# A decoder layer on eight cores: loads spread over later steps, another opening, rope queries on 128 partitions, first picks in two halves

## The diff under test

```diff
@@ opening, sync
-            def x_load(n):
-                sp.dma_start(x[:, n], io["xT"][n * P:(n + 1) * P, :]).then_inc(x_ld[n // 2], 16)
+            def x_load(pair):
+                rows = io["xT"][2 * pair * P:2 * (pair + 1) * P, :].rearrange("(n p) t -> p n t", p=P)
+                sp.dma_start(x[:, 2 * pair:2 * pair + 2], rows).then_inc(x_ld[pair], 16)
...
-            for n in range(2):
-                x_load(n)
-            w_load(0)
-            for n in range(2, KT):
-                x_load(n)
+            x_load(0)
+            for half in range(2):
+                part_ = slice(half * KT // 2, (half + 1) * KT // 2)
+                sp.dma_start(ring[0][:, part_], io["w_in"][0][:, part_]).then_inc(w_first_ld[half], 16)
+                x_load(1 + half)
+            x_load(3)
@@ sync, beside the inverse
+            sp.wait_ge(mla_dve, MLA_DVE["kpe"])
+            for i in range(1, PAIRS):
+                sp.dma_start(kpe[QUARTER[i]], kpe[rope]).then_inc(kpe_spread, 16)
...
-            paced_gate_load(2, GR)
-            paced_gate_load(3, GR + 2)
+            paced_gate_load(2, 7)
+            paced_gate_load(3, 9)
             sp.wait_ge(k_done, PAIRS)
             sp.wait_ge(v_done, TT)
-            paced_gate_load(4, 2 * GR)
+            paced_gate_load(4, 11)
             sp.wait_ge(mla_pe, MLA_PE["qpe_up"])
-            paced_gate_load(5, 2 * GR + 2)
-            sp.wait_ge(x_done, 3 * GR)
+            paced_gate_load(5, 13)
+            sp.wait_ge(x_done, 15)
...
-            paced_gate_load(6, 3 * GR + 1)
-            sp.wait_ge(x_done, 3 * GR + 3)
-            sp.dma_start(k.x_own, io["x_own"]).then_inc(up_ld, 16)
-            paced_gate_load(7, 4 * GR + 1)
+            paced_gate_load(6, 16)
+            paced_gate_load(7, 18)
@@ tensor, opening
+            pe.wait_ge(warm_ready, 1)
+            for cols in (T, T, T // 2):
+                pe.matmul(ps[:, 0, 0:cols], warm[:, 0:P], warm[:, 0:cols], start=True, stop=True)
             project_plain(0, range(KT))
...
-            project_plain(1, range(2))
+            project_plain(1, range(1))
...
-            project_plain(1, range(2, KT))
+            project_plain(1, range(1, KT))
@@ tensor, rope queries: head 2i + e at rows 32i, columns e
-                for h in range(HEADS):
+                for e in range(2):
                     for f in range(QT):
-                        last = pe.matmul(ps[rope, 4, h * C:(h + 1) * C], ...
+                        for i in range(PAIRS):
+                            h = 2 * i + e
+                            last = pe.matmul(ps[QUARTER[i], 4, e * C:(e + 1) * C], ...
-                pe.matmul(ps[rope, 5], ones[rope, 0:ROPE], qpe_sq[rope]...
+                pe.wait_ge(rope_ones_ready, 2 + 2 * PAIRS)
+                pe.matmul(ps[:, 5, 0:2 * C], rope_ones, qpe_sq...
-                pe.matmul(ps[rope, 7], k.const("rope_swap")[rope], qpe[rope]...
+                pe.matmul(ps[:, 7, 0:2 * C], swap_all, qpe...
-                if n == 19:
+                if n == 17:
                     qpe_swap()
@@ tensor, scores; score_bank(j) is 4 - 2 * (j % 2)
-                else:
-                    pe.wait_ge(exp_ready, j)
-                pe.matmul(ps[:, 4], q_bd[:, j], K[:, j], start=True, stop=False)
-                pe.matmul(ps[:, 4], qpe[rope, 2 * j:2 * j + 2]..., kpe[rope], start=False, stop=True).then_inc(s_scored, 1)
+                    pe.wait_ge(kpe_spread, 16 * (PAIRS - 1))
+                    pe.wait_ge(tf_out, GR - 1)
+                if j == 2:
+                    pe.wait_ge(exp_ready, j)
+                rope_part = lambda j_, **flags: pe.matmul(ps[:, score_bank(j_)], qpe[QUARTER[j_]]..., kpe[QUARTER[j_]], **flags)
+                if j % 2 == 0:
+                    pe.matmul(ps[:, score_bank(j)], q_bd[:, j], K[:, j], start=True, stop=False)
+                    rope_part(j, start=False, stop=True).then_inc(s_scored, 1)
+                    rope_part(j + 1, start=True, stop=False)
+                else:
+                    pe.matmul(ps[:, score_bank(j)], q_bd[:, j], K[:, j], start=False, stop=True).then_inc(s_scored, 1)
@@ scalar
-                act.wait_ge(x_ld[n // 2], 32)
+                act.wait_ge(x_ld[n // 2], 16)
+                if n % 2 == 0:
+                    act.activation(xw[:, n + 1], x[:, n + 1], ACT.Copy, scale=k.vec("norm1_w", n + 1)).then_inc(xw_odd_ready, 1)
...
-            for n in range(NPL, NPL + NPART - 1):
-                split_hi(n)
             for n in range(KT):
...
+                if n in (2, 4):
+                    split_hi(NPL + n // 2 - 1)
...
+                for i in range(1, PAIRS):
+                    last = act.activation(table[QUARTER[i], own], angle[QUARTER[TT - 1], P - C:], ACT.Sin)
@@ vector
+            dve.memset(warm, 0.0).then_inc(warm_ready, 1)
-            dve.wait_ge(vec_ld, 16 * (1 + TT))
+            dve.wait_ge(vec_ld, 16)
...
-                if n in (14, 17):
...
+                if n == 14:
                     dve.wait_ge(mla_act, MLA_ACT["qpe_sd"])
+                    link(dve.reciprocal(qpe_sd[:, :], qpe_sd[:, :]))
+                    dve.scalar_tensor_tensor(qpe[:, :], qpe[:, :], k.vec("qn_pe_w"), qpe_sd[:, :], ...
-                if n == 20:
+                if n == 19:
...
@@ gpsimd, after the level masks
+            pool.memset(rope_ones, 0.0) ... pool.memset(swap_all, 0.0) ...
+            for n, rows in enumerate(QUARTER):
+                pool.memset(rope_ones[rows, rows], 1.0).then_inc(rope_ones_ready, 1)
+                pool.tensor_copy(swap_all[rows, rows], k.const("rope_swap")[rows]).then_inc(rope_ones_ready, 1)
@@ phase_peer, vector; rows_of(l, first, n) is the index arithmetic for n picks, both sides in one instruction
+                    best_of([(cand, best, best_i, cand_rest)], slice(0, 2))
+                    rows_of(l, 0, TOPK // 2)
+                    best_of([(cand, best, best_i, cand_rest)], slice(2, 5))
+                    dve.tensor_scalar(gates[:, own], best, best[:, 0:1], None, ALU.subtract).then_inc(gate_in, 1)
+                    rows_of(l, TOPK // 2, TOPK // 2)
```

More of the change, by code:

```diff
@@ L89, in constant_array @@
     half = ROPE // 2
-    put("rope_swap", np.where((r < half) & (q == r + half), -1.0, 0) + np.where((r >= half) & (q == r - half), 1.0, 0))
+    swap = np.where((r < half) & (q == r + half), -1.0, 0) + np.where((r >= half) & (q == r - half), 1.0, 0)
+    put("rope_swap", np.tile(swap, (PAIRS, 1)))
     put("iota", np.broadcast_to(np.arange(TOPK)[None], (P, TOPK)) * 1.0)
@@ L688, in qpe_up @@
                 pe.wait_ge(k_out, PAIRS - 1)
-                for h in range(HEADS):
+                for e in range(2):
                     for f in range(QT):
-                        last = pe.matmul(ps[rope, 4, h * C:(h + 1) * C], w_uqp[:, f, h * ROPE:(h + 1) * ROPE], qd[:, f], start=f == 0, stop=f == QT - 1)
+                        for i in range(PAIRS):
+                            h = 2 * i + e
+                            last = pe.matmul(ps[QUARTER[i], 4, e * C:(e + 1) * C], w_uqp[:, f, h * ROPE:(h + 1) * ROPE], qd[:, f], start=f == 0, stop=f == QT - 1)
                 last.then_inc(mla_pe, 1)
@@ L698, in q_sums @@
                 pe.wait_ge(k_out, PAIRS)
-                pe.matmul(ps[rope, 5], ones[rope, 0:ROPE], qpe_sq[rope].rearrange("p h t -> p (h t)"), start=True, stop=True).then_inc(mla_pe, 1)
+                pe.wait_ge(rope_ones_ready, 2 + 2 * PAIRS)
+                pe.matmul(ps[:, 5, 0:2 * C], rope_ones, qpe_sq.rearrange("p h t -> p (h t)"), start=True, stop=True).then_inc(mla_pe, 1)
             def k_columns(pair):
@@ L952, in _ @@
                 for t in range(TT):
-                    last = act.activation(table[rope, t * P:(t + 1) * P], angle[QUARTER[t]], ACT.Sin)
+                    act.activation(table[rope, t * P:(t + 1) * P], angle[QUARTER[t]], ACT.Sin)
+                for i in range(1, PAIRS):
+                    last = act.activation(table[QUARTER[i], own], angle[QUARTER[TT - 1], P - C:], ACT.Sin)
                 last.then_inc(rope_ready, 1)
@@ L1715, in link_later, with rows_of @@
                 return ins
+            def rows_of(l, first, n):
+                at_, own = slice(first, first + n), slice(l * TOPK + first, l * TOPK + first + n)
+                grid = [P, 2, n, TOPK]
+                link(dve.tensor_scalar(pos[:, 0, at_], best_i[:, at_], 4, None, ALU.logical_shift_right))
+                link(dve.tensor_scalar(pos[:, 1, at_], best_i[:, at_], 15, None, ALU.bitwise_and))
+                link(dve.tensor_copy(posf[:, :, at_], pos[:, :, at_]))
+                link(dve.tensor_tensor(hit[:, :, at_], posf[:, :, at_].unsqueeze(3).to_broadcast(grid), iota.to_broadcast(grid), ALU.is_equal))
+                link(dve.tensor_tensor(hit[:, :, at_], hit[:, :, at_], keyf.unsqueeze(2).to_broadcast(grid), ALU.mult))
+                link(dve.tensor_reduce(picked[:, :, at_], hit[:, :, at_], AX.X, ALU.add))
```

(19 more changed lines are left out.)

123 lines of the change are left out of this document (65 added, 58 removed).

## What the kernel has to compute

```
xn  = rms_norm(x, norm1_w);  p = xn @ w_in                      # 1024 -> 4512
y_a = rwkv7_branch(p_rw, ...)        # token shift, LoRAs, delta-rule scan, group norm
y_b = mla_branch(q_down, kv_down, k_pe_raw, positions, ...)     # 8 heads, 64 + 32 rope
h   = x + (sigmoid(g_a) * y_a + sigmoid(g_b) * y_b) @ w_out
hn  = rms_norm(h, norm2_w)
sc  = (hn @ peer_w_query) . peer_sub_keys        # 8 heads, 2 sides, 128 keys each
top 16 of each side -> 256 sums -> top 16 = 16 experts a head, softmax gates
out = h + sum_e gate_e * gelu(hn . peer_u[e]) * peer_v[e]       # 128 experts a token
```

## Baseline

| | |
|---|---|
| median of 3 runs | 512.18 us |
| the profiled execution's own time | 514.8 us |
| its span, slowest core (core 2) | 512.9 us |
| spans of all cores | 502.5 to 512.9 us |
| PE busy / DVE busy / ACT busy | 381.2 / 307.5 / 147.1 us |
| DMA: bytes, mean rate | 111.10 MB, 217 GB/s |
| of it the gathered rows | 67.11 MB |

### Profiler output for the unedited kernel

One profiled execution on the slowest core, in us unless ns is written; L12 is line 12 of the kernel. 1 busy time (PEld: TensorE's weight loads), 2 busy tenths in 40 slices (PEclk: granted clock), 3 DMA queues, 4 the chain that ended last, 5 costly groups with the idle time before them and its releaser, 6 DMA issues. The chain is left out here.

```text
span 512.9 us, 9202 instructions; the slowest of 8 cores (502.5 to 512.9 us)
## 1 busy us (share of the span) xinstructions
PE 381.2 (74%) x3744; PEld 173.9 (34%) x3744; DVE 307.5 (60%) x671; ACT 147.1 (29%) x319; POOL 122.0 (24%) x125
## 2 busy tenths in 40 slices
PE   1998979898799588889986884256566656666656
PEld 0554434477457366635432432011111111111111
DVE  2587959957733578456542398998444444454444
ACT  3268792434456444212120211311000000000000
POOL 3860000001691000000000036437443333440000
PEclk9998989988999755699999887669655555555556
DMA  8734233113426543152799419999999999999994
GB/s 227 244 116 134 82 124 118 47 44 87 134 84 179 154 132 98 56 194 90 257 295 317 191 47 309 335 344 343 344 345 343 307 344 346 338 342 349 339 317 168
DMA packets 21642, 111.10 MB, mean 217 GB/s; under 512 B 2624, under 2 KB 3008, under 8 KB 12512
## 3 DMA queue, kind: packets, MB, share of 16 engines
q0 software_dynamic: 9504, 67.11, 38.4%
q1 hardware_dynamic: 11680, 43.17, 26.4%
q10 hardware_dynamic: 416, 0.23, 0.2%
HBM read 110.24 MB, written 0.26 MB: 215 GB/s over the span
## 5 line engine op out<-in xcount | busy, mean ns | idle before, releaser
L1642 PE MATMUL ps<-arena 128*64 128x512 f32 x256 | 112.5, 977 | 73.2 <-DVE arena L1755 71.7
L1762 DVE CUSTOM_DVE_ANT_0 arena<-arena 128x1024 f32<-128x1024 f32 x64 | 78.5, 1226 | 78.0 <-DMA arena<-in_peer_uv_dram,arena 77.8
L1782 POOL DMA_INDIRECT arena<-in_peer_uv_dram,arena x62 | 68.8, 1109 | 225.0 <-DVE arena L1736 146.4
L1642 PEld LDWEIGHTS ps<-arena 128*64 128x64 f32 x256 | 20.3, 191 | 166.0 <-issue 166.0
L1681 ACT ACTIVATE arena<-arena 128x1 f32<-128x1 f32 x64 | 13.0, 203 | 160.5 <-DVE arena L1762 159.4
L465 PE MATMUL ps<-arena 128*128 128x65 f16 (+2 forms) x408 | 52.1, 288 | 5.5 <-DVE arena L1166 5.5
L1528 POOL TENSOR_TENSOR arena<-arena,consts 128x512 f32<-128x512 f32 x20 | 25.7, 1316 | 93.4 <-PE ps L509 76.2
L465 PEld LDWEIGHTS ps<-arena 128*128 128x128 f16 (+1 forms) x408 | 26.4, 100 | 34.4 <-issue 9.6
L601 PE MATMUL ps<-arena 64*64 64x64 f32 x1152 | 29.4, 267 | 11.3 <-issue 4.9
L601 PEld LDWEIGHTS ps<-arena 64*64 64x64 f32 x1152 | 26.1, 176 | 23.6 <-issue 14.7
L481 PE MATMUL ps<-arena 128*128 128x512 f32 x48 | 22.9, 632 | 10.3 <-DVE arena L1175 10.3
(11 more groups left out here) (310 smaller groups left out, 543.7 us busy)
## 6 DMA issues: line engine op xcount, KB each, us to landing
arena<-in_w_in_dram SPq DMA_DIRECT2D x19, 512.0 KB, 3.5
arena<-in_w_gate_dram SPq DMA_DIRECT2D x16, 512.0 KB, 4.8
arena<-in_w_q_dram SPq DMA_DIRECT2D x8, 1024.0 KB, 17.3
arena<-in_w_out_dram SPq DMA_DIRECT2D x8, 512.0 KB, 5.3
arena<-in_xT_dram SPq DMA_DIRECT2D x8, 256.0 KB, 7.3
arena<-in_mla_w_o_dram SPq DMA_DIRECT2D x4, 512.0 KB
arena<-in_rw_w_o_dram SPq DMA_DIRECT2D x4, 512.0 KB
arena<-in_peer_uv_dram,arena POOLq DMA_INDIRECT x66, 46.8
```

Of the source, the lines that this page charges most:

```text
L1642: last = pe.matmul(ps[HALF[b], 5 + b], weights[:, j % 4], rows[s][:, D + b * T:D + (b + 1) * T], start=False, stop=j == PICKS - 1)
L1762: dve.tensor_tensor_reduce(junk, rows[s][:, 0:D], xrep, 1.0, 0.0, ALU.mult, ALU.add, dots[:, j:j + 1]).then_inc(dot_done, 1)
L1782: pool.indirect_dma_start(rows[s], None, io["peer_uv"], bass.IndirectOffsetOnAxis(ap=index[:, j:j + 1], axis=0)).then_inc(row_ld[s], 16)
```

## On the chip

Change in run time: -3.3%.

The kernel after takes 497.31 us (median of 4 runs, 495.73 to 503.89), the kernel before, on the same chip, 512.41 (4 runs, 512.0 to 515.93). The ratio is 0.9668, 95% interval 0.9636 to 0.9701: 15.1 us less by the medians, 17.0 by the ratio, which leaves out executions in a slower state of the chip such as the 503.89. The profiled execution took 495.73 us with a span of 493.8.

A forecast was written before the change was run, and what follows sets the result against it. The gather was taken as DMA-bound, fixed at 210 us, behind a PE, DVE and ACT chain; 3.4 + 1.5 + 3.0 + 4.9 + 2.0 + 1.0 = 15.8 us off 512.2 gave 496.4, range 490 to 501.5.

The forecast's parts named there:

- Gather unchanged: From first gathered row to the span's end: DMA-bound, stays 210 us long and moves with its start.
- First picks: DVE's search before the gather: lists read from PSUM, half a search moved behind, fewer instructions; 3.4 us less.
- Loads spread: In the inverse: PE's unexplained stops are instruction fetches behind bursts of gate loads; spreading saves 3.0 us (0 to 4.9).
- no idle time over 0.5 us: Sign to check in PE's rounds: no such idle time marked "<-issue"; such gaps would mean loads don't gate PE.
- rival C: Loads don't gate PE, or one stall moves elsewhere, and constants hold the opening: 500.7 us, chance 0.17.
- Opening: Kernel start: PE follows x sooner until constants land, and xn comes earlier, less ACT's added sines; 1.5 us (0 to 3).
- Rope queries: Rope work in and behind the inverse: fewer columns, shorter reciprocal, no wait before scores(0); 4.9 us (2.5 to 5.5).
- Scores: Chunk loop: odd chunks do L811 alone, so DVE's part starts 1.1 us earlier; 2.0 us (1.0 to 2.3).
- Clock: Granted clock, mainly in the inverse: its drop may come later; 1.0 us gained (-2 to 7).
- Rival B: Clock stays up through the inverse, with no gaps in rounds 8 to 10: 490 us, chance 0.14.
- Rival D: Slower: full clock not granted when the chunk loop begins; 518 us with 25 us at half clock, chance 0.05.
- the forecast's 287 to 289: Sign to check: first gathered row at 287 to 289 us on the slowest core, against 302.7 before.

The follow-up runs named there:

- e1_loads: Kernel before with only the gate loads spread over the inverse's rounds, x_own moved behind it, one wait a w_b tile: 0.9924 of before.
- e5_burst: Kernel after with eight pieces of gate loads 2 to 5 issued together at x_done 14 instead of one a product: 502.3 us, 0.9704 of before.
- e3_rope: Kernel before with only the rope queries on 128 partitions, block-diagonal products, copies of kpe and scores in two banks: 0.9863 of before.
- e7_onebank: Kernel after with scores in one bank again, each chunk computing its own rope part and waiting for the previous exponential: 498.87 us, 0.9667 of before.
- e10_fill_half: Kernel after with an extra unread 128-column matmul before both products of the inverse's rounds 9 to 19: 0.9728 of before.

## Looking back

### Why the forecast came out, step by step

**The whole** was forecast at 496.4 and measured at 497.31. Under that near hit the opening was too small (2.2 for 1.5), the clock too small within a sum with the rope queries that was nearly right (6.4 for 5.9), and the trace reached its first row 4 us ahead of the forecast.

**Gather unchanged**: right, to 0.7 us, by all traces. **First picks, 3.4**: right, 3.5 by the ratio and 3.6 by hw to row0 (21.2 to 17.6).

**Loads spread, 3.0**: the mechanism is right by e1_loads and e5_burst, and the size (3.9 by time, 3.6 by stages) within the bounds. But "no idle time over 0.5 us" is wrong: the whole change has 1.2 us of gaps on the mean and 4.2 on core 2, and the forecast named such gaps as a sign of rival C. I take it that one load a round is still in front of some fetches. e3_rope's gaps before pacing had grown to 3.8. The gain there is what the burst cost, not all that fetches cost. On core 2 the term as I wrote it gave 0.7, and rope and clock made it up.

**Opening, 1.5**: too small. Kernels with the old opening reach x_out0 at 136.2, 135.3, 136.0 and 136.4 us, the ten with the new one at 132.8 to 134.5, 133.8 on the mean: 2.2 less than the mean of the four. The step that I worked out held: the sum over partitions starts right behind the constants, 18.23 against 18.84 on core 2. What I left out lies behind it. From the first f16 product to `lora_pairs` it is 7.8 us instead of 9.2 (means of the cores), at full clock at 44 us where it was 0.54 (windows above). I had costed six sines against ACT's slack and expected that to eat the earlier xn; the step that failed is this one, ACT's slack as the bound of what follows. The sines came with e3_rope, on the old opening, and it reaches x_out0 at 136.0 us, before at 136.2: they cost nothing that shows.

**Rope queries, 4.9**: the stages that it touches lost 6.4 (2.8 up to x_out19 and 3.6 behind it), with the clock's share in them. The sum had 1.4 for `qpe_swap` and 0.8 for the wait of `scores(0)`, 2.2 in this last stage, and did not look at what stood around them. PE before, DVE before and PE after, core 2:

```profile
208.53 1.91 PE L713 MATMUL ps<-arena,consts 32*32 32x512 f32 x2
210.37 3.57 PE L581 MATMUL ps<-arena 64*64 64x64 f32 x62
```

```profile
212.38 0.69 DVE L1399 TENSOR_TENSOR arena<-ps,arena 128x512 f32<-128x512 f32 x1 [3.06 <-PE ps L581]
212.99 0.67 DVE L1381 TENSOR_TENSOR arena<-ps,arena 32x512 f32<-32x512 f32 x1
213.70 0.68 DVE L1382 TENSOR_TENSOR arena<-arena 32x512 f32<-32x512 f32 x1
214.41 0.68 DVE L1383 TENSOR_TENSOR arena<-arena 32x512 f32<-32x512 f32 x1
215.02 0.67 DVE L1399 TENSOR_TENSOR arena<-ps,arena 128x512 f32<-128x512 f32 x1
```

```profile
197.28 3.09 PE L599 MATMUL ps<-arena 64*64 64x64 f32 x94
```

The swap stood ahead of the last products, all 1.91 us of it on the path as I read it, and the rotation ahead of the last L1399, which the first chunks read: three times 0.68. The change puts the swap two rounds earlier, where there is slack, and leaves DVE three of 0.29. That makes up to 1.9 + 1.2 = 3.1 of the 3.6. But the clock is in it too: the last products ran at half level before (62 records in 3.57 us) and at full after (94 in 3.09). The two were not parted by a run. I costed the swap by its shrinking and not by its move.

**Scores, 2.0**: right, 2.0 by the chunk loop before and after and 2.3 by e7_onebank. The second chunk is 1.04 us shorter than the third, as forecast (5.78 to 6.82), the fourth only 0.68 (6.14).

**Clock, 1.0**: too small. The half-level time fell by 13 us. In rounds 12 to 19 e3_rope's two cores price 17 us of it at 4.7, which would make some 3.5 for 13 (an estimate, as most of the 13 lies outside these rounds). Most of it came with rope's part and stands in that term: rope and clock, forecast at 5.9, measured 6.4 together, and if the clock is 3.5 of these, rope itself gave less than its 4.9. Rival B's condition did not come, since 17 to 20 us at half level are left; that a full clock would be worth several us more, as it priced it from core 7, is borne out. Rival C's moving stall happened in part. Rival D did not come: from 200 to 240 us core 2 is at 1.00 with PE busy 37.2 of 40 us.

**Sum by the traces**: opening 2.2, loads 3.6, rope with the clock 6.4, scores 2.3, picks 3.6 make 18.1; the cores' mean end moved by 17.9. The times give less, 15.1 by medians and 17.0 by the ratio. The profiled before stood 2.4 us over its median and the profiled after 1.6 under its own. So the first row at 283.0, ahead of the forecast's 287 to 289, is what an execution on the fast side of its own median shows once the terms are 2.3 larger than I had them; that the total of 15.8 met the median within 0.9 us owes something to chance.

### What to carry to other kernels

Where TensorE stops inside a group and no semaphore ends the idle time, look for a packet of instructions that ends 1 to 2 us before its end, and for the loads issued ahead of that packet: here most of the stops went when the burst was spread over the rounds, and came back elsewhere when it was gathered. Cost a small operation by where it stands (what is queued behind it on its engine in the last round) before its duration. Price a low clock from the same rounds at both levels, on two cores or in two runs, and count stops of another cause apart: one core with two such stops made 4 to 5 us look like 2.

### What the hardware showed that was not expected

One packet of instructions behind 4 MB of loads stopped TensorE for up to 4.45 us (e5_burst, core 0), with the share of the DMA engines at 0.81 over the 14 us around it.

A granted clock of 0.81, between the two levels, set in between 251 and 301 us in ten of fourteen profiled executions, always on both cores of a pair, always behind the last gate product, while the rest of the chip had 1.00. The gather's length does not show it. No run here shows what brings it on.

Five to 22 matmuls in idle time kept the clock at full for most of a stretch that ran at half level without them, in four kernels, though not on each core: in e10_fill_half three of eight cores fell back for 17 to 27 us.
